# A hybrid decoder layer on one core: router products between wide ones, first gather as rows, first expert's turns and biases placed earlier

## What was changed

In the order of the program: the product of the compressed hidden blocks stands ahead of the turns of the first scores; the products of the compressed values are told in three steps (4, 2 and 2 of them) instead of two; the router's products stand between products of the output projection, and kept rows between those of the second half; the first expert's gather takes the one-hot tile as weights and the rows as moving data, in two banks, followed by a ScalarE copy and turns, where it had the rows as weights; the one-hot tile is told by halves of the tokens; the first expert's turns stand ahead of the gate bias, and its biases ahead of the scaling of the second expert's rows. New names of semaphores are left out.

```diff
@@ -343,7 +343,7 @@
                 elif i == NSLOT + 1:
                     sp.wait_ge(s["o_full"], 1)
                 elif i == NSLOT + 2:
-                    sp.wait_ge(s["oc_half"], 2)
+                    sp.wait_ge(s["oc_half"], 3)
                 else:
                     sp.wait_ge(s["rt_full"], NT)
                 e, j = (0, c) if c < UP_PIECES else (1, c - UP_PIECES)
@@ -635,11 +635,14 @@
             x1t_evac(2)
             act.wait_ge(s["sqy"], 2)
             square(3)
+            x1t_evac(3)
             act.wait_ge(s["sqy"], 4)
             root(1)
-            x1t_evac(3)
             act.wait_ge(s["ntop"], 1)
             nc.scalar.activation(gate, lgr, ACT.Exp).then_inc(s["gexp"], 1)
+            for half, b in enumerate((x_bank, banks[6])):
+                act.wait_ge(s["xfill"], half + 1)
+                nc.scalar.copy(xg[:, 256 * half:256 * (half + 1)], b[:, 0:256]).then_inc(s["xg_first"], 1)
 
             def glu_out(c, g=None):
                 consumed(act, c, g)
@@ -738,10 +741,11 @@
 
             def first_rows_in():
                 for half, b in enumerate((x_bank, banks[6])):
-                    k = slice(4 * half, 4 * half + 4)
-                    dve.wait_ge(s["xfill"], half + 1)
-                    V.tensor_tensor(xs[:, k, :], b[:].rearrange("p (k n) -> p k n", k=DK)[:, k, :],
-                                    bc(gt2[:, DK + 4 * half:DK + 4 * half + 4], CAP), ALU.mult)\
+                    c = slice(UP_K * half, UP_K * (half + 1))
+                    dve.wait_ge(s["xt_first"], half + 1)
+                    V.tensor_tensor(xs[:].rearrange("p (b c) n -> p b c n", b=2)[:, :, c, :],
+                                    b[:, 0:256].rearrange("p (c b n) -> p b c n", c=UP_K, b=2),
+                                    bc(gt2[:, DK:2 * DK].rearrange("p (b c) -> p b c", b=2)[:, :, c], CAP), ALU.mult)\
                         .then_inc(s["xs" if half else "xs_first"], 1)
 
             dve.wait_ge(s["g1_full"], 1)
@@ -972,7 +976,7 @@
             gr4 = gr[:].rearrange("p t (h d) -> p (t h) d", h=GH)
             V.tensor_tensor(gr4, gr4, glag[:].unsqueeze(1).to_broadcast([P, NT * GH, DV]), ALU.mult).then_inc(s["grg"], 1)
 
-            dve.wait_ge(s["oc_half"], 2)
+            dve.wait_ge(s["oc_half"], 3)
             V.tensor_copy(ot[:, 0:4, P:S], banks[5][:].rearrange("p (k t) -> p k t", k=4)).then_inc(s["ot_late"], 1)
 
             msv = ms_g.rearrange("p t (h r) -> p t h r", r=2)
@@ -1046,7 +1050,7 @@
             for ti in range(NT):
                 last = V.tensor_scalar(onehot[:, ti, :], iota_f[:], posm[:, ti, 0:1], rs_y[:, ti:ti + 1],
                                        ALU.is_equal, ALU.mult)
-            last.then_inc(s["onehot"], 1)
+                last.then_inc(s["onehot" if ti else "oh_first"], 1)
             for r in range(1, ROUNDS):
                 link(V.tensor_scalar(posm[:, :, r * E:(r + 1) * E], posm[:, :, 0:E], -1.0 * CAP * r, None, ALU.add))
             dve.wait_ge(s["cnt_full"], 1)
@@ -1074,12 +1078,14 @@
                 V.tensor_copy(gu[:, 1, :].rearrange("p (i q) -> p q i", i=DN_K),
                               up_banks[1][:].rearrange("p (q i) -> p q i", i=DN_K)).then_inc(s["gu_lo"], 1)
 
-            def swiglu(n, behind=False):
+            def swiglu_in(n):
                 bias = bias_t[:].rearrange("p (a b c) e -> p a c b e", a=2, b=2)[:, :, :, :, bass.ds(n % E, 1)]
                 for a, dst, told in ((0, glu, "glu_in"), (1, lin, "lin_in")):
                     dve.wait_ge(s["up_t"], n * 2 + (a + 1))
                     V.tensor_tensor(dst[:], up_banks[a][:].rearrange("p (c b n) -> p c b n", c=4, b=2),
                                     bias[:, a].to_broadcast([P, 4, 2, CAP]), ALU.add).then_inc(s[told], 1)
+
+            def swiglu(n, behind=False):
                 dve.wait_ge(s["glu_in"], n + 1)
                 V.tensor_scalar(glu[:], glu[:], LIMIT, None, ALU.min).then_inc(s["clamp"], 1)
                 dve.wait_ge(s["lin_in"], n + 1)
@@ -1101,9 +1107,10 @@
             lin_out(UP_PIECES - 1)
             dve.wait_ge(s["xfill"], 3)
             one_hot(2)
+            swiglu_in(0)
             rows_in(1)
+            swiglu(0)
             slot_gates(0)
-            swiglu(0)
             dve.wait_ge(s["rounds"], 1)
             groups = dve.value_load(rounds_i[0:1, 0:1], min_val=GROUPS[0], max_val=GROUPS[-1])
             with dve.Fori(0, groups) as g:
@@ -1115,11 +1122,13 @@
                     rows_in(it + 1)
                     dve.wait_ge(s["slots"], it)
                     slot_gates(it)
+                    swiglu_in(it)
                     swiglu(it)
             last_step = dve.snap(groups * NSTEP + 1, min_val=E - 1, max_val=NSTEP * GROUPS[-1] + 1)
             lin_out(body_piece(0, UP_PIECES - 1), groups)
             dve.wait_ge(s["slots"], last_step)
             slot_gates(last_step)
+            swiglu_in(last_step)
             swiglu(last_step, behind=True)
             for half in range(2):
                 cols = slice(S * half, S * (half + 1))
@@ -1317,13 +1326,13 @@
             last.then_inc(s["ht_full"], 1)
             scores(1)
             project(7, 1)
-            turned(0)
             pe.wait_ge(s["hidt"], 1)
             for c in range(2):
                 for k in range(2):
                     last = mm(banks[5][0:NCW, 256 + c * DH:256 + (c + 1) * DH], hidt[:, k, CH * c:CH * c + NCW],
                               w2[:, c, k, :], start=k == 0, stop=k == 1)
             last.then_inc(s["kc_full"], 1)
+            turned(0)
             project(8, 0)
             values(0)
             scores(2)
@@ -1416,16 +1425,23 @@
             state_part(0)
             state_part(1).then_inc(s["o_full"], 1)
             pe.wait_ge(s["pct"], 2)
-            for swap in range(2):
+            def compressed_values(a, ti, swap):
+                h = ti ^ swap
+                return mm(banks[4 + ti][a * DH:(a + 1) * DH, h * 256:(h + 1) * 256],
+                          vcs[h * HKO:h * HKO + NCMP, :],
+                          pt[h * HKO:h * HKO + NCMP, ti, :].rearrange("p (g a q) -> p a g q", a=2, q=P)[:, a],
+                          start=False, stop=True, skip_group_check=True)
+
+            for a in range(2):
+                for ti in range(NT):
+                    last = compressed_values(a, ti, 0)
+            last.then_inc(s["oc_half"], 1)
+            pe.wait_ge(s["oc_half"], 1)
+            for ti in range(NT):
                 for a in range(2):
-                    for ti in range(NT):
-                        h = ti ^ swap
-                        last = mm(banks[4 + ti][a * DH:(a + 1) * DH, h * 256:(h + 1) * 256],
-                                  vcs[h * HKO:h * HKO + NCMP, :],
-                                  pt[h * HKO:h * HKO + NCMP, ti, :].rearrange("p (g a q) -> p a g q", a=2, q=P)[:, a],
-                                  start=False, stop=True, skip_group_check=True)
+                    last = compressed_values(a, ti, 1)
                 last.then_inc(s["oc_half"], 1)
-                pe.wait_ge(s["oc_half"], swap + 1)
+            pe.wait_ge(s["oc_half"], 3)
 
             def project_out(q, first, end):
                 m, ti = QUARTERS[q]
@@ -1459,7 +1475,7 @@
                 last.then_inc(s["x1t_full"], 1)
 
             def route(ti, first, end):
-                pe.wait_ge(s["x1t"], 2 * ti + 2)
+                pe.wait_ge(s["x1t"], 2 * ti + (1 if end <= 4 else 2))
                 for k in range(first, end):
                     last = mm(banks[4 + ti][:, 0:E], x1t[:, k, ti * P:(ti + 1) * P], wrt[:, k, :],
                               start=k == 0, stop=k == DK - 1)
@@ -1485,15 +1501,18 @@
             rows_turned(0)
             project_out(2, 4, DK)
             rows_turned(1)
-            project_out(3, 4, DK)
+            project_out(3, 4, 6)
+            route(0, 0, 3)
+            project_out(3, 6, 7)
+            route(0, 3, 6)
+            project_out(3, 7, DK)
             rows_turned(2)
-            route(0, 0, 3)
+            route(0, 6, DK)
             rows_turned(3)
-            route(0, 3, DK)
-            route(1, 0, DK)
-
-            pe.wait_ge(s["x1"], 4)
-            keep_rows(0, 3)
+            route(1, 0, 4)
+            keep_rows(0, 1)
+            route(1, 4, DK)
+            keep_rows(1, 4)
             pe.wait_ge(s["msk"], 2)
             mm(banks[6][:, 0:NT * E], stri[:], msk.rearrange("p t e -> p (t e)"), start=True, stop=False)
             mm(banks[6][:, E:2 * E], ones[:], msk[:, 0, :], start=False, stop=True).then_inc(s["pos_full"], 1)
@@ -1558,36 +1577,42 @@
                                   ys[m * CAP:(m + 1) * CAP, :], start=False, stop=True, skip_group_check=True)
                     last.then_inc(s["comb"], 1)
 
-            keep_rows(3, 5)
+            keep_rows(4, 6)
             pe.wait_ge(s["x1t"], 4)
-            pe.wait_ge(s["onehot"], 1)
-            for k in range(DK):
-                b = x_bank if k < 4 else banks[6]
```

(25 more changed lines are left out.)

## The program it belongs to

```python
h = rms_norm(x, norm1_g)
proj = h @ w_in                                  # split into NSA and GLA parts
x = x + concat([nsa_mixer(...), gla_mixer(...)]) @ w_out
h2 = rms_norm(x, norm2_g)
# moe_ffn: 256 tokens, 32 experts, top 4 of them for each token
logits = h2 @ w_router + b_router
gate = softmax(top_k(logits, 4))
for e in range(32):                              # w_gate_up 1024x2048, w_down 1024x1024
    hgu = xb @ w_gate_up[e] + b_gate_up[e]       # xb: the rows of h2 that chose e
    ye = clamped_swiglu(hgu) @ w_down[e] + b_down[e]
x = x + segment_sum(ye * gate)
```

## Baseline

| | |
|---|---|
| median of 3 runs | 1095.17 us (1094.85 to 1095.33) |
| the profiled execution's own time | 1094.88 us |
| its span | 1093.1 us |
| TensorE matmul busy | 1029.1 us, 94% |
| VectorE, ScalarE busy | 296.1 us, 170.4 us |
| read from HBM | 424.62 MB, 389 GB/s over the span |

### Its profile

One profiled execution on the slowest core, in us unless ns is written; L12 is line 12 of the kernel. 1 busy time (PEld: TensorE's weight loads), 2 busy tenths in 40 slices (PEclk: granted clock), 3 DMA queues, 4 the chain that ended last, 5 costly groups with the idle time before them and its releaser, 6 DMA issues.

```text
span 1093.1 us, 12321 instructions
## 1 busy us (share of the span) xinstructions
PE 1029.1 (94%) x4944; PEld 416.5 (38%) x4944; DVE 296.1 (27%) x667; ACT 170.4 (16%) x325; POOL 14.6 (1%) x42
## 2 busy tenths in 40 slices
PE   8999999999999999999999999999999999999997
PEld 5555646333333333333333333333333332333333
DVE  1564633222222222222222212222222112222212
ACT  2333421111111111111111101111111011111101
POOL 5000000000000000000000000000000000000000
PEclk9899999999999999999999999999999999999999
DMA  9917437999999999999999999999999999999997
GB/s 318 346 66 288 174 154 308 385 429 427 428 427 429 428 429 429 428 429 429 428 429 429 427 429 429 427 429 429 427 429 429 427 430 429 425 430 430 425 429 271
DMA packets 47046, 425.97 MB, mean 390 GB/s; under 512 B 4821, under 2 KB 15121, under 8 KB 22673
## 3 DMA queue, kind: packets, MB, share of 16 engines
q1 hardware_dynamic: 45360, 424.79, 93.2%
q0 software_dynamic: 608, 0.83, 0.3%
q10 hardware_dynamic: 1056, 0.07, 0.1%
HBM read 424.62 MB, written 1.05 MB: 389 GB/s over the span
## 4 chain that ended last, share of the span: by engine, by line
PE 61%; DMA 36%; DVE 1%; ACT 1%; issue 1%; SPq 0%; DVEq 0%
DMA stage<-in_w_down 36%; PE bank L1525 24%; PE bank L1534 11%; PE bank L1161 6%; PE bank L1557 4%; PE bank L1435 3%; PE bank L1508 2%; PE bank L1549 2%; PE bank L1516 1%; PE bank L1230 1%; ACT pgt L659 1%; PE bank L1542 1%; PE bank L1633 1%; PE bank L1177 1%; PE bank L1190 1%
## 5 line engine op out<-in xcount | busy, mean ns | idle before, releaser
L1525 PE MATMUL bank<-stage,xs 128*64 128x512 f32 x2048 | 450.3, 595 | 19.5 <-DMA stage<-in_w_gate_up 17.4
L1525 PEld LDWEIGHTS bank<-stage,xs 128*64 128x64 f32 x2048 | 143.3, 137 | 321.8 <-issue 279.4
L1534 PE MATMUL bank<-stage,actf 128*64 128x512 f32 x992 | 222.2, 594 | 17.1 <-DMA stage<-in_w_down 17.1
L1074 DVE COPY gu<-bank 128x512 f32<-128x512 f32 x32 | 37.9, 1186 | 408.4 <-PE bank L1525 408.4
L1534 PEld LDWEIGHTS bank<-stage,actf 128*64 128x64 f32 x992 | 70.2, 137 | 163.3 <-issue 128.0
L646 ACT COPY gu<-bank 128x512 f32<-128x512 f32 x32 | 37.7, 1179 | 452.0 <-PE bank L1525 452.0
L734 DVE TENSOR_TENSOR xs<-bank,gt 128x512 f32<-128x512 f32 x31 | 21.4, 692 | 228.3 <-PE bank L1516 228.3
L1557 PE MATMUL bank<-ys,pgt 64*128 64x512 f32 x248 | 61.6, 611 | 16.6 <-ACT pgt L659 16.6
L1161 PE MATMUL bank<-stage,xt 128*128 128x512 f32 x160 | 74.4, 613 | 0.0
L1508 PE MATMUL bank<-xr,onehot 128*64 128x512 f32 x248 | 58.5, 592 | 0.0
L651 ACT COPY ys<-bank 128x512 f32<-128x512 f32 x31 | 18.2, 587 | 214.3 <-PE bank L1534 214.3
(11 more groups left out here) (305 smaller groups left out, 524.0 us busy)
## 6 DMA issues: line engine op xcount, KB each, us to landing
stage<-in_w_gate_up SPq DMA_DIRECT2D x128, 2048.0 KB, 43.8
stage<-in_w_down SPq DMA_DIRECT2D x62, 2048.0 KB, 41.9
stage<-in_w_in SPq DMA_DIRECT2D x5, 2048.0 KB, 23.9
stage<-in_w_out SPq DMA_DIRECT2D x2, 2048.0 KB, 8.8
stage<-in_w_down SPq DMA_DIRECT2D x4, 1024.0 KB, 27.6
stage<-in_cmp_w_k SPq DMA_DIRECT2D x1, 2048.0 KB, 24.0
stage<-in_cmp_w_v SPq DMA_DIRECT2D x1, 2048.0 KB, 20.5
stage<-in_w_in SPq DMA_DIRECT2D x2, 560.0 KB, 6.6
```

The costliest lines, as they stand in the source:

```text
L1074: V.tensor_copy(gu[:, 1, :].rearrange("p (i q) -> p q i", i=DN_K), up_banks[1][:].rearrange("p (q i) -> p q i", i=DN_K)).then_inc(s["gu_lo ...
L1525: last = mm(up_banks[a][b * CAP:(b + 1) * CAP, :], xs[:, k, :], w[:, kk, FF * a + 512 * b:FF * a + 512 * (b + 1)], start=k == 0, stop=k == ...
L1534: last = mm(bank[b * CAP:(b + 1) * CAP, :], actf[:, kk, j, :], w[:, kk, 512 * b:512 * (b + 1)], start=j == 0 and kk == 0, stop=j == DN_PIE ...
```

## A guess before measuring

The prediction took weight loads to bound the experts, with TensorE's work counting only up to the second expert's first piece. Gains of 4.7 us less 0.4 us gave 4.3 us, so 1090.9 us, range 1089.3 to 1092.9 us.

## On the chip

The kernel needs nearly the same time, 0.49% less.

| | before | after |
|---|---|---|
| median of 20 runs each, side by side | 1097.26 us (1092.62 to 1104.34) | 1091.67 us (1089.59 to 1094.51) |
| ratio | | 0.9951, 95% interval 0.9935 to 0.9968 |
| the profiled execution's own time | 1094.88 us | 1091.76 us |
| its span | 1093.1 us | 1090.0 us |

The kernel became faster by 0.49%: 5.4 us of 1097.3, with an interval from 3.5 to 7.1 us. A turn is a transpose on TensorE, and a step is told when its semaphore is raised.

A forecast was written before the change was run, and what follows sets the result against it.

The forecast's parts named there:

- what TensorE gains up to the first piece that the second expert uses reaches the end whole: Before the fifteenth weight piece is issued: TensorE's gains shorten the kernel fully while the 206.5 to 210 us load hole lasts.
- wait on the scaled scores filled: TensorE's 0.8 us wait on the scaled scores: the compressed product placed there fills most of it, 0.6 us.
- compressed values told in three steps: TensorE's 0.5 us wait behind the compressed values: splitting their signal fills most of it, 0.4 us.
- router between wide products (clock): Kept rows behind the router's narrow products, at half clock near 174 us: wide products between them gain 1.0 us.
- first gather as rows: First expert's gather, 3.71 us: as rows about 1.72 us plus about 1 us of copy and turns, gaining 1.0 us.
- first expert's turns and biases: Waits around the first expert: moved work fills the 0.5 us gate-copy wait and 1.2 us of the 2.0 us bias wait.
- new short waits: Allowance for short waits that the change might newly create: 0.4 us taken off the summed gain.
- The rival: First expert's 14 us of products: clock falls to half, costing up to 14 us, about 1104 us; chance of slower 0.03.

## Review

### Why the prediction was right, and where a step missed

The prediction was 1090.9 us (1089.3 to 1092.9), 4.3 us below the time before; measured were 1091.67 us and a gain of 5.4 us (3.5 to 7.1). That the total came so close is partly luck. The 4.3 us were taken off 1095.17 us, the median of 3 runs; 20 runs beside the changed kernel gave 1097.26 us for the kernel before, and 4.3 us off that is 1093.0 us, just past the end of the range. The gain was larger than forecast, and the two misses nearly cancel.

**The main cause: TensorE frees the first places of the ring about 4 us earlier, and from then on the weight loads alone set the end.** The prediction said that what TensorE gains up to the first piece that the second expert uses reaches the end whole, and later gains are worth nothing. That held. The fifteenth piece was issued at 203.08 instead of 207.13 us, and from that issue to the end it takes 885.7 to 887.5 us in all eight traces. With 25.75 us of extra products put ahead of the first expert the changed kernel took 1117.29 us, 25.6 us more; with the same products spread over six later steps it took 1092.42 us, 0.75 us more, since TensorE's waits for weights shrank from 35.2 to 11.9 us.

**The terms.** Four were measured by putting that part alone back in the changed kernel and reading the time between two events of the trace, one trace each. The split of the compressed values is what is left when the turns of the first scores are put back:

| part | predicted | measured |
|---|---|---|
| wait on the scaled scores filled | 0.6 us | 0.8 us |
| compressed values told in three steps | 0.4 us | 0.0 us |
| router between wide products (clock) | 1.0 us | 1.37 us |
| first gather as rows | 1.0 us | 0.96 us |
| first expert's turns and biases | 1.7 us | 1.56 us |
| new short waits | -0.4 us | not seen apart |
| sum | 4.3 us | 4.7 us; 4.50 us for all at once |

The last figure is what the traces of the two kernels show: 0.80 us less from the start of the key and query turns to the eighth piece, 3.70 us less from there to the fifteenth. The issue came only 4.05 us earlier because this trace of the kernel after began those turns 0.45 us later.

**The step that failed** is "the split of the compressed values fills most of the 0.5 us one, 0.4 us". TensorE waits behind the last four products of the compressed values, and a signal after the first two was to let ScalarE's copy start early; for that these two would have had to end well ahead of the other two. But the four run together: their eight instructions of 0.37 to 0.43 us fit in 0.66 us, and the copy began only 0.03 us earlier. TensorE still waits 0.5 us there, most of it for this copy of 0.37 us, though the row of the profile names TensorE's own last product. The other terms made up for it: the clock was worth 1.37 instead of 1.0 us, since six instructions of kept rows take 2.72 us at half clock and 1.38 us at full clock; the wait on the scores yielded 0.8 us; and the 0.4 us taken off for new short waits did not show.

**The rival did not happen.** The strongest way to a slower kernel was a clock that falls to half in the first expert's products, because the new copy and turns leave TensorE thinner ahead of them. The clock stayed at 1.00 in the first expert's products, which took 13.92 us against 13.88.

**What stays open.** The traces account for 4.5 us, and the median fell by 5.6 us. The interval of the ratio covers both, so the rest may be scatter. Runs of the kernel before reached 1104.34 us and those of the kernel after only 1094.51; no trace was taken of such a long run. The mean granted clock of each run says what kind of thing it is. In 13 more runs of the kernel before, the three longest (1103.03 to 1104.50 us) had 0.988, and the other ten (1093.96 to 1098.30 us) 0.992 to 0.997; the 20 runs of the kernel after had 0.995 to 0.998. A mean clock lower by 0.007 over 1100 us is, by estimate, 7.7 us of full-clock work lost, about the 8 to 9 us by which those three are longer than the runs at 0.995. So in the long runs TensorE spent more time at half clock. Where in the kernel, and whether the new order prevents it, these runs do not show.

### What to carry to other kernels

Where loads bound the long loop, find the first load that waits for compute to free its place: time saved ahead of that release moves the end one for one, time saved behind it only lengthens a wait. Measure small parts between two events of one trace, not by totals that scatter by several times their size. Before a signal is split, look at whether the pieces end at different times: products that run together end together. And check the releaser that a profile names against the times: one that ended 0.5 us before the wait did is not what ended it. And where a long run of narrow products is followed by half clock, put wide ones in between, since what is dear is the wide work behind it.

### What the runs showed of the hardware that was not expected

The clock can fall in the front in some executions and not in others of the same instructions. In three of the seven traces of the kernel after and its variants, products and turns of the attention met half clock near 130 us. In the kernel with extra products inside the experts the stretch reads

```profile
128.60:132.40 3.80, 3.80 (x28) 3.46 (x27) 2.99 (x15) 1.76 (x5) 0.00 (x0) 0.55 1.01 427
```

and in the kernel after

```profile
128.50:132.30 3.80, 3.80 (x42) 3.54 (x40) 2.98 (x15) 2.13 (x5) 0.00 (x0) 1.00 1.02 431
```

In the first of them a group of value products took 1.87 us and a group of turns 1.80 us, where both take 1.02 us at full clock, and from the start of the key and query turns to the issue of the eighth weight piece it was 101.94 us instead of 100.42: 1.5 us, as much as the largest part of the change. With the router's order put back the fifteenth piece was issued at 205.93 us, 2.85 us behind the kernel after: the order is worth 1.37 us of that, and this other fall of the clock the rest. TensorE is busy all the time in both lines; what decides between them these traces do not show.
